# Small gates r and i ahead of the large gate projection in the recurrent stage of a two-layer decoder trunk

**Trace summary.** One profiled execution on the slowest core, in us unless ns is written; L12 is line 12 of the kernel. 1 busy time (PEld: TensorE's weight loads), 2 busy tenths in 40 slices (PEclk: granted clock), 3 DMA queues, 4 the chain that ended last, 5 costly groups with the idle time before them and its releaser, 6 DMA issues.

```text
span 3401.2 us, 42435 instructions; the slowest of 8 cores (3385.8 to 3401.2 us)
## 1 busy us (share of the span) xinstructions
PE 2956.9 (87%) x14452; PEld 1275.7 (38%) x14736; DVE 1508.9 (44%) x1981; ACT 1479.5 (43%) x1832; POOL 287.0 (8%) x263
## 2 busy tenths in 40 slices
PE   1999998888888888859999989999966766799997
PEld 0444443333343332214444434444422322344443
DVE  2232225556657557652323252323357686322225
ACT  4201015789988899982010151010266564411112
POOL 1010000000000000000000000000014232000000
PEclk8999999999999999979999999999988998899999
DMA  9356531132131320301323221314122325024232
GB/s 189 50 75 92 81 46 19 25 44 32 26 50 17 53 32 13 44 13 19 44 32 44 36 33 26 50 25 52 25 38 32 50 38 68 13 27 54 31 45 99
DMA packets 228062, 151.56 MB, mean 45 GB/s; under 512 B 22672, under 2 KB 218640, under 8 KB 227856
## 3 DMA queue, kind: packets, MB, share of 16 engines
q0 software_dynamic: 219184, 131.84, 29.3%
q1 hardware_dynamic: 8672, 16.99, 1.5%
HBM read 272.25 MB, written 8.39 MB: 83 GB/s over the span
## 4 chain that ended last, share of the span: by engine, by line
PE 71%; ACT 11%; DVE 7%; issue 7%; DMA 3%; POOL 1%; DVEq 0%; ACTq 0%; SPq 0%; POOLq 0%
PE bank L393 71%; ACT sp_sb L720 3%; DVE nrm L937 2%; DVE w_sb L1050 2%; ACT gelu L720 2%; DVE xT L970 2%; ACT E_sb L720 1%; DMA wslot<-mod_w 1%; ACT e_sb L720 1%; ACT hT L720 1%; DVE xc L1112 1%; ACT L720 1%; POOL nrm L1222 1%; ACT ib L720 1%; ACT nrm L720 0%
## 5 line engine op out<-in xcount | busy, mean ns | idle before, releaser
L393 PE MATMUL bank<-hT,wslot 128*128 128x512 bf16 x6639 | 1516.6, 385 | 101.8 <-ACT gelu L720 59.5
L393 PEld LDWEIGHTS bank<-hT,wslot 128*128 128x128 bf16 x6784 | 661.0, 99 | 918.5 <-issue 170.8
L720 ACT ACTIVATE sg<-bank 128x512 f32<-128x512 f32 x352 | 209.7, 597 | 1445.2 <-PE bank L393 1445.2
L987 DVE TENSOR_TENSOR actT<-bank,sg 128x512 bf16<-128x512 f32 x352 | 243.2, 692 | 977.5 <-PE bank L393 966.2
L393 PE MATMUL bank<-actT,wslot 128*128 128x512 bf16 x2755 | 612.0, 379 | 8.8 <-DVE xT L970 4.9
L970 DVE SCALAR_TENSOR_TENSOR xT<-bank,gsc,xT 128x512 f32<-128x512 f32 x576 | 426.3, 749 | 356.5 <-PE bank L393 354.1
L1050 DVE TENSOR_TENSOR w_sb<-e_sb,E_sb 128x1024 bf16<-128x1024 f32 (+2 forms) x320 | 340.5, 1064 | 277.5 <-ACT E_sb L720 274.9
L393 PEld LDWEIGHTS bank<-actT,wslot 128*128 128x128 bf16 x2816 | 272.6, 98 | 341.8 <-issue 31.8
L393 PE MATMUL bank<-sp_sb,cbf 128*128 128x512 bf16 (+3 forms) x1173 | 309.3, 351 | 62.7 <-ACT sp_sb L720 34.3
L720 ACT ACTIVATE E_sb<-bank 128x1024 f32<-128x1024 f32 (+2 forms) x320 | 286.3, 895 | 65.1 <-PE bank L393 63.4
L720 ACT ACTIVATE sp_sb<-e_sb 128x1024 bf16<-128x1024 f32 (+2 forms) x320 | 295.2, 923 | 23.9 <-DVE e_sb L1039 21.8
(11 more groups left out here) (65 smaller groups left out, 1341.1 us busy)
## 6 DMA issues: line engine op xcount, KB each, us to landing
wslot<-ffn_w_gu POOLq DMA_DIRECT2D x88, 512.0 KB, 7.5
wslot<-mod_w POOLq DMA_DIRECT2D x36, 1024.0 KB, 11.4
wslot<-ffn_w_down POOLq DMA_DIRECT2D x32, 512.0 KB, 5.4
wslot<-lru_w_in POOLq DMA_DIRECT2D x20, 512.0 KB, 6.5
xT<-x SPq DMA_DIRECT2D x4, 2048.0 KB, 20.2
out<-onT SPq DMA_DIRECT2D x8, 1024.0 KB, 4.2
wslot<-ffn_w_down POOLq DMA_DIRECT2D x8, 768.0 KB, 7.0
wslot<-sb_w_qkv POOLq DMA_DIRECT2D x16, 256.0 KB, 5.2
```

The lines of the kernel that those rows point to most:

```text
L393: return h.matmul(out, lhsT=lhsT, rhs=rhs, start=first, stop=final, skip_group_check=skip)
L720: h.activation(out=out, in_=in_, func=func, **kw).then_inc(sig[name].sem, sig[name].mark(key))
L987: done(h.tensor_tensor(out=actT[:, fa - g0, cols(t)], in0=banks[2 + n % 2][:], in1=sgs[n % 2][:], op=ALU.mult), "act_set", (l, f, n))
```

**Old kernel.**

| | before |
|---|---|
| median of 3 runs | 3404.45 us (3400.0 to 3421.05) |
| profiled execution | 3402.78 us, span of its slowest core 3401.2 us |
| spans of the 8 cores | 3385.8 to 3401.2 us |
| granted TensorE clock, mean | 0.952 to 0.960 of full speed |
| busy over the span | TensorE 87%, VectorE 44%, ScalarE 43%, GpSimd 8% |
| recurrent stage, first x branch to last output group | about 2,504 to 2,884 us of the span |
| busy in 2,560 to 2,590 us (first half of the sequence) | TensorE 18.7, VectorE 23.9, ScalarE 19.5, GpSimd 12.6 of 30 us |
| busy in 2,740 to 2,770 us (second half) | TensorE 20.3, VectorE 23.7, ScalarE 18.1, GpSimd 7.5 of 30 us |

**Computes.**

```python
def rglru_block(h, w_in, conv_w, conv_b, w_r, b_r, w_i, b_i, lam, w_out):
    gate, xb = jnp.split(h @ w_in, 2, axis=-1)            # 1024 -> 2 x 1280
    xp = jnp.pad(xb, ((0, 0), (CONV_W - 1, 0), (0, 0)))
    xc = conv_b + xp[:, 0:S] * conv_w[0]
    for tap in range(1, CONV_W):                          # 4 taps
        xc = xc + xp[:, tap:tap + S] * conv_w[tap]
    xblk = xc.reshape(B, S, LRU_BLOCKS, LRU_BLOCK_W)      # 10 blocks of 128
    r = jax.nn.sigmoid(jnp.einsum('bsnk,nkj->bsnj', xblk, w_r).reshape(B, S, D_RNN) + b_r)
    i = jax.nn.sigmoid(jnp.einsum('bsnk,nkj->bsnj', xblk, w_i).reshape(B, S, D_RNN) + b_i)
    log_a = -LRU_C * r.astype(jnp.float32) * jax.nn.softplus(-lam.astype(jnp.float32))
    a = jnp.exp(log_a)
    b = jnp.sqrt(-jnp.expm1(2.0 * log_a)) * (i * xc).astype(jnp.float32)
    _, hs = lax.associative_scan(_lin_rec_combine, (a, b), axis=1)
    y = jax.nn.gelu(gate) * hs.astype(h.dtype)
    return y @ w_out
```

**Modification.** In TensorE's program both halves of the gate projection move from ahead of the gates r and i (one of them ahead of the first four output groups) to behind them, ahead of the last four output groups. The order of the weight units follows: the output weights of a turn come ahead of its gate weights. GpSimd issues each turn's weights up to the gate weights at the start of the turn, and no longer issues the next gate weights in the middle of it.

```diff
     for i in range(-1, len(LRU_ITS)):
         if i + 2 < len(LRU_ITS):
             win_unit("xb", i + 2, DRNN + LRU_ITS[i + 2][1] * 256)
+        if i in LO_AT:
+            lo(*LO_AT[i])
         if i + 1 < len(LRU_ITS):
             win_unit("gate", i + 1, LRU_ITS[i + 1][1] * 256)
-        if i in LO_AT:
-            lo(*LO_AT[i])
...
                 if i + 2 <= last:
                     xbranch(i + 2, 0, (0, 1))
-                if i + 1 <= last:
-                    gate(i + 1, 0)
                 if i in LO_AT:
                     out_proj(i, range(0, 4))
                 if i + 1 <= last:
-                    gate(i + 1, 1)
                     gates_ri(i + 1, 0, 0)
                     if i + 2 <= last:
                         xbranch(i + 2, 1, (0,))
...
                     gates_ri(i + 1, 1, 0)
                     gates_ri(i + 1, 1, 1)
+                    gate(i + 1, 0)
+                    gate(i + 1, 1)
                 if i in LO_AT:
                     out_proj(i, range(4, 8))
...
         for i in range(-1, last):
-            load_to(index["gate", i + 1] + (2 if i in LO_AT else 1))
+            load_to(index["gate", i + 1] + 1)
             if i + 3 <= last:
                 load_to(index["xb", i + 3] + 1)
             ix(i + 1, 0)
-            load_to(index["gate", i + 2] + 1 if i + 2 <= last else index["lo", 1, 1, 0] + 1)
             ix(i + 1, 1)
```

**Effect.** About level: a run takes 0.39% more time than it did.

| | before | after |
|---|---|---|
| median of 20 runs each | 3403.91 us | 3421.88 us |
| ratio after to before, 95% interval | | 1.0039 (1.0028 to 1.0049), about 13 us slower |
| profiled execution, span of its slowest core | 3402.78, 3401.2 us (core 4) | 3413.99, 3412.4 us (core 0) |

What follows compares the result with a forecast made beforehand. The prediction saw the change act only in the recurrent stage, where TensorE waits 59.5 us for the GELUs: gains of about 28 us less losses of about 22 us, net 6 us shorter, 3398 us, range 3380 to 3416.

Steps and rivals of the forecast that it cites:

- opening iteration: Recurrent stage, first iteration, which has no earlier scan to wait for: small gates ahead of the projection gain about 6 us.
- three iterations of the first half: Sigmoids wait for the previous scan, VectorE's 5.82 us idle ahead of a convolution goes; 3.7 us each, 11 in three iterations.
- early output groups ahead of the projection, turns 3 and 8: VectorE's 6.16 us wait for the first groups shrinks; twice some 4 to 5 us back, the rest a wait for weights.
- smaller waits: Recurrent stage: smaller waits, not named one by one, add a gain of 2 us.
- late groups behind the projection, turns 3 to 6: Second four output groups stand behind the 7.07 us projection; VectorE waits some 4 to 5 us longer, four times, 18 us lost.
- turns 8 and 9: Iteration 8: last groups late too, and the next output weights come only after the last square; 4 to 5 us lost.
- strongest way to the other side: Late output groups cost the whole 7.07 us in five iterations (35 us), first half gives only 20; about 3419 us.

**Why the prediction was wrong.**

The kernel became 0.39% slower (interval 0.28 to 0.49%), 13 us or about 3417 us by the ratio, with a median of all 20 runs of 3421.88 us. Forecast was 3398 us, within 3380 to 3416, and 6 us faster than before. The prediction set a gain of 28 us (no wait for the GELUs in the first half, first output groups earlier) against a loss of 22 us (late output groups behind the projection). Both mechanisms acted. The sum failed in two terms: a gain of 8 to 10 us in turns 3 and 8 that did not come, and a cost of 7 us, TensorE at half clock, that was not in it.

The table sets each term beside what was measured, by the start of each scan on VectorE. Two kernels in it fill TensorE's wait for the scan in turns 3 to 6 with 3.6 us of matmuls that nothing reads. The stretch from the scan of iteration 3 to that of iteration 7 took 133.88 us before, 157.55 us in the changed kernel, 150.60 us in the changed kernel with this filler, and 131.45 us with the filler and the late output groups put back ahead of the projection.

| term of the sum | forecast | measured | from |
|---|---|---|---|
| opening iteration | -6 | -5.5 | after less before |
| three iterations of the first half | -11 | -12.2 | after less before |
| early output groups ahead of the projection, turns 3 and 8 | -8 to -10 | 0 | after less before; -9.4 once their weights are issued a turn earlier |
| smaller waits | -2 | -2.4, a remainder | 131.45 less 133.88 |
| late groups behind the projection, turns 3 to 6 | +18 | +19.2 | 150.60 less 131.45 |
| TensorE at half clock, turns 3 to 6 | not in the sum | +7.0 | 157.55 less 150.60 |
| turns 8 and 9 | +4 to 5 | +6.4 | after less before |

The main cause of the slowdown is the place of the gate projection in the turns with output groups. Its 7.07 us now stand between the small gates and the last four output groups; VectorE makes the residual updates of these groups ahead of the next convolution, and that convolution opens the chain of the next scan. VectorE's wait ahead of the fifth update grew from 4.3 to 4.9 us to 10.5 to 11.0 us in each of turns 3 to 6, and the stretch from scan 3 to scan 7 from 133.88 to 157.55 us. With the last four groups alone put back ahead of the projection, the kernel took 14 to 15 us less than the changed one and that stretch 142.06 us. With the new order kept only in the turns without output groups, the kernel took 0.9948 of the time before (0.9929 to 0.9968), and that stretch 133.41 us. This part of the prediction was right, in sign and nearly in size.

The step that failed first: VectorE waited 6.16 us for the first output groups of a turn that follows one without, and with these groups ahead of the projection "twice some 4 to 5 us come back", in turns 3 and 8. Nothing came back. VectorE waited 5.11 and 1.51 us for the first two groups of turn 3 afterwards, and the interval up to the scan of iteration 3 became 4.1 us shorter, as did the two intervals without output groups ahead of it. The projection had hidden the landing of the output weights: they were issued at 2636.15 us and used at 2645.98 us before, and issued at 2617.39 us and waited for until 2624.71 us after, 7.3 us later. The forecast named a wait for weights "just in time" and gave it less than half of the 6.16 us; it was all of it. The 7.1 us from issue to landing of such a load stood in the trace before. With these weights issued one turn earlier the kernel took about 12 us less than the changed one, and the intervals from scan 2 to 3 and 7 to 8 were 4.8 and 4.6 us shorter.

The step that failed second: the sum took the time of TensorE's matmuls as fixed. Before, the projection kept TensorE busy up to the small gates of turns 3 to 6, and ahead of the second of them it waited 0.4 to 1.3 us for the scan. Afterwards it was done early and waited 3.7 to 4.3 us, and the work behind that wait ran at or near half clock (0.52 to 0.64 granted; 8 matmuls of the x branch in 2.9 to 3.5 us for 1.89). That work lies on the path to the late groups. The filler in the wait made the stretch 7.0 us shorter in the changed kernel, and 10.6 us shorter with the late groups ahead of the projection, where the groups themselves had begun at half clock too. That is also why putting the late groups back alone gave only 14 to 15 us where 22 to 26 were expected.

The first half was sized well: 17.7 us gained by the scan of iteration 3, against 17 from its two terms, with the two products at 4.5 us together as in the one turn of the kernel before that already waited for the scan.

The prediction's strongest way to the other side, a loss of 35 us against a gain of 20, had the sign and, with 3419 us, nearly the time. That was luck: the late groups cost 19.2 us in four turns, not 35 in five, and the first half gave 17.7, not 20.

What stays open: the split of the 23.7 us from scan 3 to 7 rests on single traces, and on its order. Taken without the filler, the place of the late groups is worth 15.5 us (157.55 less 142.06) and the clock, with those groups back, 10.6 us (142.06 less 131.45). The "place" also holds what the 4.49, 2.59 and 2.67 us of TensorE's waits for output weights in turns 4 to 6 cost, as these went with it. The -2.4 us is a remainder and was not traced to the smaller waits of the forecast. In turns 8 and 9 the 6.4 us are not split: with the late groups put back and the weights issued early, 6.3 us were left, and VectorE waited 7.45 us behind the projection that stood ahead of the groups of turn 9; keeping the old order in those turns gave 25.06 us from scan 8 to 9, as before.

**What to carry to other kernels.**

A piece of work that "nothing needs now" still covers something: before it is moved, look up what its time hides (here the 7 us landing of weights, and a TensorE kept busy up to its next wait and so at full clock), and what stands behind its new place. Moved work is best put into the wait that the move opens; here turns 3 to 6 took no longer than before with the projection behind the late output groups and the wait for the scan filled with matmuls that nothing reads (131.45 us against 133.88). Half of the projection, 16 matmuls and about 3.6 us, waits for the same GELU as the filler did and could stand in its place; this was not tried. Where one order serves turns of two kinds, sum each kind alone: the new order was worth 18 us in one kind and cost 30 in the other.

**What the runs showed of the hardware.**

In turns 3 to 6 of the changed kernel TensorE ran 8 matmuls at full clock (1.89 us), waited 3.7 to 4.3 us, and then ran the next 8 at a granted clock of 0.52 to 0.64 (2.9 to 3.5 us); after waits of 0.3 to 1.3 us in the kernel before they took 1.89 us. The length of the wait alone doesn't settle it. A wait of 3.55 us in the kernel before was followed by full clock, and a wait of 1.69 us there was followed by full clock in turn 3 and by 0.62 in turn 4, with much the same rows ahead:

```profile
2664.57 5.34 PE L393 MATMUL bank<-yT,wslot 128*128 128x512 bf16 x24 [1.69 <-ACT ib L720]
...
2699.28 7.25 PE L393 MATMUL bank<-yT,wslot 128*128 128x512 bf16 x23 [1.69 <-ACT ib L720]
```

With filler and late groups first, turn 3 shows the same: 8 matmuls at 1.00, then four more in three short bursts and the 1.69 us wait, and the groups began at 0.58; in turn 4, behind the same rows, they ran at full clock (24 in 5.56 us).

```profile
2639.80:2641.50 1.70, 1.70 (x9) 0.78 (x8) 1.70 (x4) 0.97 (x2) 0.00 (x0) 1.00 0.00 0
2645.50:2648.00 2.50, 2.50 (x7) 0.95 (x8) 0.02 (x1) 2.49 (x3) 2.35 (x2) 0.58 0.93 125
```

VectorE's product with the GELU, 1.22 us alone, took 3.31 us when GpSimd's product of two SBUF tensors ran beside it. The Trainium skill, page "SBUF — State Buffer", section "SBUF: two separate sides", has VectorE and GpSimd share one port pair that is held for a whole instruction, also against a VectorE operation with two SBUF inputs; the trace agrees: in turn 2 after, GpSimd's product ran from 2603.29 to 2605.96 us, and VectorE's began at 2603.73 and ended at 2607.04, 1.08 us after GpSimd's end.

```profile
2603.29 2.67 POOL L1212 TENSOR_TENSOR ib<-ib,xc 128x1024 f32<-128x1024 f32 x1 [10.82 <-ACT ib L719]
```
